# Attention kernel: V as the stationary operand in column halves, tiles in rising and falling order, score banks by width

## The diff under test

The units of a head pair are now taken in the order of their tiles, differential and MLA side by side: rising in one head pair, falling in the next. PV handles both kinds of a tile together: V (64 columns) is stationary and the turned map (128 columns) streams, the differential product written to PSUM partitions 0 to 63, the MLA product to 64 to 127. The result stands with the head dimension on the partitions, so at the end of a head pair ScalarE copies two banks to SBUF (`copy_o`), TensorE turns eight tiles (`turn_o`) and VectorE scales them (`o_out`). A map up to four tiles wide takes one score bank and a wider one two, of four in all. The turned maps have six buffers, not four, the unturned ones are given out by kind, and the second norm's gain row, whose place the copied output takes, is loaded after the last turn.

```diff
@@ -78,9 +78,7 @@
 
 
 
-DIFF_TILES = [7, 0, 6, 1, 5, 2, 4, 3]
-MLA_TILES = [0, 7, 1, 6, 2, 5, 3, 4]
-UNITS = [unit for p in range(DH) for d, m in zip(DIFF_TILES, MLA_TILES) for unit in ((0, p, d), (1, p, m))]
+UNITS = [(kind, p, i if p % 2 == 0 else T - 1 - i) for p in range(DH) for i in range(T) for kind in range(2)]
 NU = len(UNITS)
 PAIR = NU // DH
 
...
@@ -98,12 +96,60 @@
 
 AHEAD = 3
 NYG = 4
-NPM = AHEAD + 1
+NV = NU // 2
 
 
 MAPS_BEFORE = [sum(maps_of(v) for v in range(u)) for u in range(NU + 1)]
-DIFFS_BEFORE = [sum(1 - UNITS[v][0] for v in range(u)) for u in range(NU + 1)]
-CHUNKS_BEFORE = [sum(len(chunks_of(v)) for v in range(u)) for u in range(NU + 1)]
+CHUNKS_BEFORE = [sum(len(chunks_of(w)) for w in range(u)) for u in range(NU + 1)]
+PAIRED_BEFORE = [CHUNKS_BEFORE[2 * v] // 2 for v in range(NV + 1)]
+NPT = 6
+
+
+def number_turns():
+
+    order, after = [], []
+    for u in range(NU):
+        if u > PAIR and u % PAIR == 3:
+            order += [("o", 2 * (u // PAIR) - 2 + half) for half in range(2)]
+        order += [("p", CHUNKS_BEFORE[u] + k) for k in range(len(chunks_of(u)))]
+        after.append(len(order))
+    order += [("o", 2 * DH - 2 + half) for half in range(2)]
+    return order, {k: n for n, k in enumerate(order)}, after
+
+
+TURNS, TURN, TURNED = number_turns()
+
+
+def place_scores():
+
+    places, holder, b = [], {}, 0
+    for s, n in enumerate(UNITS[u][2] + 1 for u in range(NU) for _ in range(maps_of(u))):
+        size = 1 if n <= 4 else 2
+        b += (b % size)
+        b %= 4
+        banks = range(b, b + size)
+        places.append((b, max([holder[k] + 1 for k in banks if k in holder], default=0)))
+        for k in banks:
+            holder[k] = s
+        b = (b + size) % 4
+    return places
+
+
+PLACES = place_scores()
+
+
+CHUNKS = [(u, c) for u in range(NU) for c in range(len(chunks_of(u)))]
+
+
+def paired(r):
+
+    u, c = CHUNKS[r]
+    return PAIRED_BEFORE[u // 2] + c + 1
+
+
+def map_at(u, m):
+
+    return 6 + u // 2 % 2 if UNITS[u][0] else 2 * (u // 2 % 3) + m
 
 
 def number_projections():
...
@@ -360,7 +406,7 @@
         top[0] = QRAW
         qraw, qsq, uw = new(MH, MQK), new(MH, MQK), new(MH, 2, MR)
         osq = at(scratch, T * 64)
-        PT = [at(scratch + 512 + 512 * k, 512) for k in range(4)]
+        PT = [at(scratch + 512 + 512 * k, 512) for k in range(5)] + [at(156 * KB, 512)]
 
         sq = [at(scratch + 384 * k, 384) for k in range(2)]
         qn = [at(scratch + 768 + 576 * k, 576) for k in range(2)]
...
@@ -602,6 +646,10 @@
                         sp.wait_ge(dv_h2, i - 1)
                         sp.wait_ge(s_x1s[i % 2], 16 * (i // 2))
                     sp.dma_start(xr[i % 2], xrd[tile(i), :]).then_inc(s_xr[i % 2], 16)
+                    if i == 1:
+                        sp.wait_ge(pe_t, len(TURNS))
+                        src = a["rows"][bass.ds(l, 1), R_G2:R_G2 + KC, :].rearrange("o r p -> o (r p)")
+                        sp.dma_start(g2row, src.to_broadcast([P, D])).then_inc(s_wr, 16)
                     if i >= 1:
                         store_tile(i - 1)
                 store_tile(T - 1)
...
@@ -985,15 +1033,22 @@
 
                     for c, (lo, hi) in enumerate(chunks_of(u)):
                         r = CHUNKS_BEFORE[u] + c
-                        act.wait_ge(pe_t, r + 1)
-                        if r >= 4:
-                            act.wait_ge(pe_v, r - 3)
+                        act.wait_ge(pe_t, TURN["p", r] + 1)
+                        if r >= NPT:
+                            act.wait_ge(pe_v, paired(r - NPT))
                         n = (hi - lo) * P
-                        A(PT[r % 4][:, 0:n], bank(4 + r % 2, 0, n), ACT.Copy).then_inc(a_pt, 1)
+                        A(PT[r % NPT][:, 0:n], bank(4 + TURN["p", r] % 2, 0, n), ACT.Copy).then_inc(a_pt, 1)
+
+                def copy_o(p):
+
+                    act.wait_ge(pe_v, PAIRED_BEFORE[T * (p + 1)])
+                    if p >= 1:
+                        act.wait_ge(pe_t, TURN["o", 2 * p - 1] + 1)
+                    A(oT, PS[:, 6 * 512:8 * 512], ACT.Copy).then_inc(a_oc, 1)
 
                 def square_o(h):
 
-                    act.wait_ge(dv_o, h + 1)
+                    act.wait_ge(dv_o, 2 * (h // 2) + 2)
                     if h >= 1:
                         act.wait_ge(dv_os, h)
                     o = 64 * (h // 2 + DH * (h % 2))
...
@@ -1425,12 +1482,13 @@
                     kind, n, i = UNITS[u]
                     nk = (i + 1) * P
                     for m in range(maps_of(u)):
-                        k = 2 * (u % NPM) + m
+                        k = map_at(u, m)
                         s = MAPS_BEFORE[u] + m
                         dve.wait_ge(pe_s, s + 1)
-                        if u >= NPM:
-                            dve.wait_ge(pe_t, CHUNKS_BEFORE[u - AHEAD])
-                        V.tensor_tensor_reduce(Pm[u % NPM][m][:, 0:nk], PS[:, (s % 2) * 1024:(s % 2) * 1024 + nk],
+                        if u >= 6 - 2 * kind:
+                            dve.wait_ge(pe_t, TURNED[u - 6 + 2 * kind])
+                        o = PLACES[s][0] * 512
+                        V.tensor_tensor_reduce(Pm[k][:, 0:nk], PS[:, o:o + nk],
                                                (mask if kind else dist)[:, SEQ - nk:SEQ],
                                                -1.0 if kind else -SLOPE[n], 3.0e38, ALU.add,
                                                ALU.min, mxs[:, k:k + 1]).then_inc(dv_pass, 1)
...
@@ -1438,30 +1496,35 @@
                 def o_out(h):
 
-                    p, kind = h // 2, h % 2
-                    dve.wait_ge(pe_v, CHUNKS_BEFORE[PAIR * (p + 1) - 1 + kind])
-                    o = 64 * (p + DH * kind)
-                    chain[0] += 1
-                    V.memset(tmp1, 0.0).then_inc(dv_ch, 1)
-                    dve.wait_ge(dv_ch, chain[0])
-                    V.tensor_tensor(O[:, :, o:o + 64], bank(6 + kind).rearrange("p (t d) -> p t d", t=T),
-                                    spread(rinv[:, 2 * kind + p % 2, :, 0], 2, [P, T, 64]), ALU.mult).then_inc(dv_o, 1)
+                    p, half = h // 2, h % 2
+                    n = TURN["o", h]
+                    dve.wait_ge(pe_t, n + 1)
+                    if half == 0:
+                        chain[0] += 1
+                        V.memset(tmp1, 0.0).then_inc(dv_ch, 1)
+                        dve.wait_ge(dv_ch, chain[0])
+                    for kind in range(2):
+                        o, lo = 64 * (p + DH * kind), 4 * (half ^ kind)
+                        ins = V.tensor_tensor(O[:, lo:lo + 4, o:o + 64],
+                                              bank(4 + n % 2).rearrange("p (t d) -> p t d", t=4)[:, :, 64 * kind:64 * kind + 64],
+                                              spread(rinv[:, 2 * kind + p % 2, lo:lo + 4, 0], 2, [P, 4, 64]), ALU.mult)
+                    ins.then_inc(dv_o, 1)
 
                 def sum_o(h):
                     dve.wait_ge(a_o, h + 1)
...
@@ -1991,9 +2055,9 @@
                         pe.wait_ge(s_st[n % 2], 96 * (n // 2 + 1))
                     for m in range(maps_of(u)):
                         s = MAPS_BEFORE[u] + m
-                        if s >= 2:
-                            pe.wait_ge(dv_pass, s - 1)
-                        o = (s % 2) * 1024
+                        if PLACES[s][1]:
+                            pe.wait_ge(dv_pass, PLACES[s][1])
+                        o = PLACES[s][0] * 512
                         if kind:
                             lhs, rhs = qTm[:, n, tile(i)], kTm[:, n, 0:nk]
                         else:
...
@@ -2004,31 +2068,49 @@
                             ins = MM(PS[:, o + c:o + c + w], lhs, rhs[:, c:c + w], start=True, stop=True)
                         ins.then_inc(pe_s, 1)
 
+                def turned(n):
+
+                    if n >= 2:
+                        kind, k = TURNS[n - 2]
+                        pe.wait_ge(dv_o if kind == "o" else a_pt, k + 1)
+                    return 4 + n % 2
+
                 def turn_p(u):
+
                     if UNITS[u][0]:
                         pe.wait_ge(a_exp, MAPS_BEFORE[u + 1])
                     else:
-                        pe.wait_ge(dv_comb, DIFFS_BEFORE[u + 1])
+                        pe.wait_ge(dv_comb, u // 2 + 1)
                     for c, (lo, hi) in enumerate(chunks_of(u)):
-                        r = CHUNKS_BEFORE[u] + c
-                        if r >= 2:
-                            pe.wait_ge(a_pt, r - 1)
+                        b = turned(TURN["p", CHUNKS_BEFORE[u] + c])
                         for k in range(lo, hi):
-                            ins = TR(bank(4 + r % 2, (k - lo) * P, (k - lo) * P + P),
-                                     Pm[u % NPM][0][:, k * P:k * P + P], ident)
+                            ins = TR(bank(b, (k - lo) * P, (k - lo) * P + P), Pm[map_at(u, 0)][:, k * P:k * P + P],
+                                     ident)
```

(84 more changed lines are left out.)

## The computation

```python
D_MODEL, SEQ, DEPTH, CHUNK, Q_BLOCK = 1024, 1024, 2, 64, 128
DIFF_HEADS, DIFF_HEAD_DIM, DIFF_V_DIM = 6, 32, 64
MLA_HEADS, MLA_QK_DIM, MLA_V_DIM = 6, 96, 64
...
    # differential attention, per block of 128 queries (keys up to kv_end only)
    s = jnp.einsum('bqhmd,bkhmd->bmhqk', q[:, q0:q1], k[:, :kv_end]).astype(f32) * scale + bias   # ALiBi, chunk mask
    p = jax.nn.softmax(s, axis=-1)
    p_diff = p[:, 0] - lam * p[:, 1]
    o = jnp.einsum('bhqk,bkhd->bqhd', p_diff.astype(v.dtype), v[:, :kv_end])
...
    # latent attention (MLA), per block of 128 queries
    s = jnp.einsum('bqhd,bkhd->bhqk', q[:, q0:q1], k[:, :kv_end]).astype(jnp.float32) * scale
    p = jax.nn.softmax(jnp.where(allowed, s, -jnp.inf), axis=-1)
    o = jnp.einsum('bhqk,bkhd->bqhd', p.astype(v.dtype), v[:, :kv_end])
...
    x = x + jnp.concatenate([y_lru, y_diff, y_mla], axis=-1) @ w_out[l]
    x = x + hierarchical_moe(rms_norm(x, norm2_g[l]), ...)
```

## Baseline

| | |
|---|---|
| time, median of 3 (lowest to highest) | 2063.24 us (2063.14 to 2063.71) |
| the profiled execution's own time | 2063.05 us |
| its span in the trace | 2061.1 us |
| TensorE busy | 1924.8 us (93%) |
| VectorE busy | 1328.4 us (64%) |
| ScalarE busy | 1086.5 us (53%) |
| GpSimd busy | 370.4 us (18%) |
| chain that ended last: TensorE, VectorE, ScalarE | 83%, 7%, 2% |
| of the chain: PV L2030, scores L2004, turning L2017 | 7%, 7%, 4% |

### Its profile

How to read it: one execution, slowest core, us unless ns; L and a number is a source line. 1 busy time by engine, 2 the same in 40 slices (tenths; PEclk the granted TensorE clock), 3 DMA queues, 4 the chain that set the end, 5 groups by cost and what they waited for, 6 DMA issues and landing times.

```text
span 2061.1 us, 29345 instructions
## 1 busy us (share of the span) xinstructions
PE 1924.8 (93%) x9946; PEld 1493.8 (72%) x9946; DVE 1328.4 (64%) x2591; ACT 1086.5 (53%) x2014; POOL 370.4 (18%) x326
## 2 busy tenths in 40 slices
PE   7999989999999999999489999899999999999991
PEld 4689658888787777776347896588887877777770
DVE  2566668888555766666355566688885658666664
ACT  3435358788211666666333444587881126666660
POOL 1000250000001233333120003400000012333330
PEclk9999989999999999999789999899999999999996
DMA  6023201213125999998640232021122269999978
GB/s 258 31 92 127 62 0 32 62 32 113 62 102 200 378 347 361 368 368 306 262 171 31 96 123 62 1 49 45 32 113 81 104 254 361 356 368 368 365 253 325
DMA packets 118608, 366.87 MB, mean 178 GB/s; under 512 B 19178, under 2 KB 27988, under 8 KB 118484
## 3 DMA queue, kind: packets, MB, share of 16 engines
q1 hardware_dynamic: 98900, 327.50, 44.7%
q0 software_dynamic: 18432, 33.60, 4.3%
q10 hardware_dynamic: 1152, 4.19, 0.5%
HBM read 323.28 MB, written 75.50 MB: 193 GB/s over the span
## 4 chain that ended last, share of the span: by engine, by line
PE 83%; DVE 7%; issue 3%; DMA 2%; ACT 2%; POOL 2%; PEldq 0%; ACTq 0%; SPq 0%; another core or an unknown queue 0%; POOLq 0%; DVEq 0%
PE PS L2184 16%; PE PS L1864 12%; PE PS L2205 10%; PE PS L2138 9%; PE PS L2030 7%; PE PS L2004 7%; PE PS L1832 5%; PE PS L2017 4%; PE PS L2169 3%; DVE mem L1433 1%; DMA mem<-in_exp_w 1%; PE PS L1948 1%; PE PS L1810 1%; PE PS L2084 1%; PE PS L1824 1%
## 5 line engine op out<-in xcount | busy, mean ns | idle before, releaser
L1697 DVE TENSOR_TENSOR w_up_low<-mem,w_up_high 128x2048 fp32r<-128x2048 f32 x128 | 287.6, 2289 | 195.5 <-ACT w_up_high L1062 195.4
L981 ACT ACTIVATE mem<-mem 128x1024 f32<-128x1024 f32 (+7 forms) x288 | 221.1, 770 | 85.4 <-DVE mem L1433 85.3
L1433 DVE CUSTOM_DVE_ANT_0 mem<-PS,mem 128x1024 f32<-128x1024 f32 (+7 forms) x288 | 210.6, 755 | 71.6 <-PE PS L2004 57.4
L1062 ACT ACTIVATE w_up_high<-mem 128x2048 fp32r<-128x2048 f32 x128 | 237.5, 1906 | 27.1 <-DMA mem<-in_exp_w 27.0
L2205 PE MATMUL PS<-mem 128*128 128x512 f32 x512 | 232.0, 596 | 2.5 <-ACT mem L1081 2.5
L2030 PEld LDWEIGHTS PS<-mem 128*128 128x128 f32 x1728 | 216.8, 192 | 21.8 <-issue 10.6
L671 POOL TENSOR_SCALAR mem<-mem 128x1 f32<-128x1 f32 (+3 forms) x90 | 22.2, 246 | 1145.1 <-ACT mem L926 401.6
L2184 PE MATMUL PS<-w_up_high,rows_high 128*128 128x512 f32 x512 | 223.0, 436 | 0.6 <-DVE rows_low L1705 0.5
L2030 PE MATMUL PS<-mem 128*128 128x64 f32 x1728 | 215.4, 270 | 0.0
L2184 PE MATMUL PS<-w_up_high,rows_low 128*128 128x512 f32 x512 | 200.2, 391 | 0.0
L2184 PE MATMUL PS<-w_up_low,rows_high 128*128 128x512 f32 x512 | 199.4, 389 | 0.0
(11 more groups left out here) (283 smaller groups left out, 3654.5 us busy)
## 6 DMA issues: line engine op xcount, KB each, us to landing
mem<-in_exp_w SPq DMA_DIRECT2D x192, 1024.0 KB, 15.3
mem<-y_rows SPq DMA_DIRECT2D x32, 512.0 KB, 7.8
mem<-in_w_in SPq DMA_DIRECT2D x6, 1536.0 KB, 7.0
k_stack<-qk_parts SPq DMA_DIRECT2D x36, 256.0 KB, 4.3
q_stack<-qk_parts SPq DMA_DIRECT2D x36, 256.0 KB, 6.4
out<-mem SPq DMA_DIRECT2D x2, 4096.0 KB, 15.0
mem<-in_w_out SPq DMA_DIRECT2D x16, 512.0 KB, 8.0
mem<-out SPq DMA_DIRECT2D x16, 512.0 KB, 4.3
```

Source lines behind the costliest of these rows:

```text
L981: A(v, v, ACT.Exp, bias=mxs[:, k:k + 1], scale=-1.0, accum_out=sums[:, k:k + 1]).then_inc(a_exp, 1)
L1062: A(w_up_hi[b % 2][c].bitcast(F32R), w_up[b % 4][c], ACT.Copy).then_inc(m_wh, 1)
L1433: V.tensor_tensor_reduce(Pm[u % NPM][m][:, 0:nk], PS[:, (s % 2) * 1024:(s % 2) * 1024 + nk], (mask if kind else dist)[:, SEQ - nk:SEQ], -1 ...
L1697: V.tensor_tensor(w_up_lo[b % 4][c].bitcast(F32R), w_up[b % 4][c], w_up_hi[b % 2][c], ALU.subtract).then_inc(m_wl, 1)
```

## On the chip

Run time stayed within half a per cent, up by 0.21%.

The changed kernel takes 2068.59 us (median of 19; before 2064.05, also of 19). The ratio is 1.0021, 95% interval 1.0014 to 1.0028: slower by about 0.2%. The profiled execution took 2068.74 us with a span of 2066.7. The forecast was 2030 us, range 2010 to 2056, so the time lies outside it and on the other side of "no change".

What follows compares the result with a forecast made beforehand. TensorE bounds attention at 35.5 of 36 us per pair; its work falls to 28.8, other engines floor it at 30.6, pace 33. Twelve times 3 saves 36 us, less about 3 exposed: 2030 us, range 2010 to 2056.

Steps and rivals of the forecast that it cites:

- What bounds attention before: Layer one's attention: TensorE sets the pace, with PV 15.7, transposes 8.1 and scores 11.7, together 35.5 of 36 us per pair.
- That the column halves overlap: PV: differential product in the lower column half, MLA in the upper, streaming together; PV falls from 15.7 to 8.1 us per pair.
- What TensorE has left to do: Attention, per head pair: with the faster PV and 0.9 us of output transposes TensorE would need about 28.8 us.
- The hand-off at a pair's end: End of each head pair: eight output transposes add 0.9 us on TensorE, a 1024-column copy under 1.15 us on ScalarE.
- The step that failed: Attention pace: ScalarE and VectorE allow no pair below some 30.6 us; with waits and like-sized neighbouring tiles, 33 us.
- The strongest way to the other side: PV: halves do not overlap, PV costs 16.1 us, each pair 1.3 us longer, about 2079 us; chance of slower 0.13.
- The score banks: Attention scores: giving out the PSUM score banks by map width should hardly count.
- The later load of the gain row: Second norm's gain row, loaded after the last turn: should hardly count.

## Looking back

### Why the prediction was wrong

**The main cause of the result.** The new PV needs the differential and the MLA map of the same tile side by side, and its output must be copied, turned and scaled at the end of every head pair. The order of units made for it and this hand-off give back all that the overlap of the column halves saves. At full clock two head pairs take 72.38 us before and 75.16 with the new order alone put into the kernel before. They take 72.88 with the new PV and its hand-off too but the old score slots, 72.16 with the whole change, and 69.35 with the copy and the turning of the output left out of it (the values scaled there are not the right ones, the other work of attention is the same). Per head pair that is +1.4 us for the order, -1.1 for the new PV with its hand-off and -0.4 for the banks, together -0.1; with 1.4 for the hand-off by itself, the new PV alone gives -2.5. Each price was measured with the other parts as just told, and need not be the same beside others.

**The kernel times.** The order alone took the kernel from 2064.2 to 2095.6 us; with the new PV and the old score slots it was 2078.0, with the whole change 2068.6: +31.4, -17.6 and -9.4. About half of the first is not the order at full clock, which by the pace would cost six times 2.78, or 16.7 us, an estimate: the four runs with the order alone go from 2079.1 us at a mean granted clock of 0.965 to 2105.3 at 0.950. The steady pace of the whole change, -1.3 us over twelve pairs, leaves the loss of 4.5 us to the end of each layer's attention, where 9.3 us pass from PV to the first turn of the finished output instead of 5.5.

**What bounds attention before: right.** The prediction took TensorE for the pace setter, 35.5 of 36 us per pair. TensorE was busy 72.1 of 72.4 us over two pairs.

**That the column halves overlap: right.** The prediction let the differential product in the lower half of the columns and the MLA product in the upper one stream at the same time. A record of each half starts every 0.11 us, and PV takes 9.7 us per pair in the changed kernel by the lengths of its blocks, which include what the prediction's 8.1 us of starts left out, the last record's length in each. The Trainium skill, TensorE: Matmul & The Clock Gate, in its part on packing small matmuls, has such column tiles run at the same time; the trace agrees, with starts 0.01 to 0.02 us apart.

**What TensorE has left to do: too small.** The sum gave 28.8 us per pair; in the changed kernel TensorE is busy 33.0, by lengths that take in the last record of each block. The sum left out going from full width to the half-width columns and back. Where a full-width operation follows PV it starts 0.20 us after PV's last record instead of 0.10 to 0.11, and PV's first record comes 0.09 us later behind its predecessor than before. That is 0.19 us for each of eight blocks, an estimate of 1.5 us per pair or 18 us in all. The Trainium skill, TensorEngine Tiling (Array Packing), under its key properties, says that a change of tiling mode drains TensorE. By that rule each block pays at both ends, and the trace agrees, with the 0.10 and 0.09 us. The rest of the difference was not split up.

**The hand-off at a pair's end: priced as work, not as a relay.** The prediction counted 0.9 us of transpositions and a copy under 1.15 us, each on its own engine. In the trace they are a relay: copy, turn, scale, and only then the next bias and the next exponential. At the end of a pair among narrow tiles VectorE is idle for 1.3 us and ScalarE for 2.2. With the copy and the transpositions left out a pair took 34.7 us instead of 36.1, so the relay costs 1.4 us per pair. Behind each layer's last pair the prediction took off about 3 us in all. There the time from the end of PV to the first turn of the finished output went from 5.5 to 9.3 us in each layer, 7.7 in all. In layer one it is 7.8 us with the hand-off left out and 7.9 with the order alone, so the larger part of the increase is not the hand-off. Some of it is the clock: the sixteen records of another product that TensorE makes between the last PV and that turn take 5.4 us in the kernel before, 8.2 with the order alone, 6.7 with the hand-off left out and 6.6 in the changed kernel.

**The step that failed.** The prediction took the busiest other engine's work, 30.6 us per pair, for the floor and put the pace at 33: 2.4 us for the waits between engines and for tiles of like size side by side. The floor was about right (ScalarE is busy 30.3 us per pair), but the pace came out at 36.1, so the waits are 5.5 us and not 2.4, and no engine is full: TensorE 66.0, ScalarE 60.7, VectorE 59.7 of 72.2 us. The two parts with a measured price are the order, 1.4 us per pair with the old PV, and the hand-off, 1.4. Neither was in the sum by itself, and together they are about the 3.1 us by which the pace missed; whether they add up in that way was not tested. With the hand-off out a pair still takes 34.7.

**The clock, which the prediction did not price.** With the order alone two pairs took 86.0 us where the granted clock fell to 0.50 behind the narrow tiles, and 75.2 where it did not. In the changed kernel, whose last pair of a layer ends on narrow tiles, TensorE is busy 15.0 us from 510 to 530 us at a mean clock of 0.74; in the kernel before it is busy 17.7 there at 1.00. Over the attention of both layers the mean clock went from 0.97 and 0.98 to 0.95 and 0.94. How much of the 4.5 us that is was not measured.

**The strongest way to the other side: the wrong one.** It was named as halves that do not overlap, 2079 us. They do; the time ended on that side by the order and the hand-off, of which this way had only 0.9 us of transpositions per pair.

**What was ruled out.** TensorE did not leave the path: 5.7 us more of PV on it lengthened two pairs by 3.8. The score banks were no brake: old slots cost 9.4 us more, where the prediction let the banks hardly count. The later load of the gain row was not tried by itself. And setting a wide tile of one kind beside a narrow one of the other is not enough: with one kind rising where the other falls, and the old PV, the time was 2110.2 us. Nor is alternating wide and narrow tiles with both kinds at the same tile: under the new PV that took 2092.7. The kernel before does both at once. Why its order keeps TensorE full, where the others tried do not, stays open. Two units of lookahead instead of three cost the changed kernel 13.2 us at equal work, so its pace depends on the lookahead; four took 2296.2 us, with VectorE waiting 35.1 of 100 us for one of the two MLA buffers, and say nothing of more lookahead with enough buffers.

### What to carry to other kernels

Where several engines go through one fixed list of units, the order of the list is a term of the sum: run the new order with the old code alone before crediting the new code with anything. A floor by the busiest engine's total is reached only if buffers and lookahead can fill the waits; here two other engines stood at 82 and 83% of the time, TensorE's work fell by 6.1 us per two pairs, and the pace by 0.2. And price a stage that passes from engine to engine by its length end to end, not by the work it puts on each.

### What the runs showed that was not expected

TensorE overlapped the column halves also where they were issued in groups. In the changed kernel with each chunk's differential products ahead of its MLA products, four differential records (two products) ahead of four MLA ones made a PV block 0.67 us long, about as long as with them interleaved (0.66). With eight ahead of eight it was 1.59 us, against 1.10 interleaved and, an estimate, about 16 x 0.11 + 0.16 = 1.9 if they had gone in turn. The timeline of that kernel, six ahead of six, has the first MLA record start before the differential ones issued ahead of it have all started:

```profile
383.59 0.55 PE L2110 MATMUL PS<-mem 128*64 128x128 f32 x3
383.86 0.32 PE L2114 MATMUL PS<-mem 128*64 128x128 f32 x1
383.97 0.27 PE L2110 MATMUL PS<-mem 128*64 128x128 f32 x1
384.02 0.27 PE L2114 MATMUL PS<-mem 128*64 128x128 f32 x1
```

Three differential records start, then the first MLA record at 383.86, and the fourth differential one only at 383.97. Record starts are partly modelled, but the length of the block stands by itself: 1.14 us, against 0.88 interleaved and some 1.5 in turn.

Of the orders run, none but the first kernel's own keeps TensorE full: two pairs with the old PV took 72.4, 75.2 and 80.0 us at equal work and full clock.
